# Three more norms summed on GpSimd ahead of one ones-product, and key blocks spread over six PSUM banks

### What does this kernel compute?

```python
def rms_norm_2(x, gain):
    x32 = x.astype(jnp.float32)
    y = x32 * lax.rsqrt(jnp.mean(x32 * x32, axis=-1, keepdims=True) + RMS_EPS)
    return (y * gain.astype(jnp.float32)).astype(x.dtype)

def mla_mixer(h, w_in, q_a_g, w_q_b, kv_a_g, w_kv_b, q_norm_g, k_norm_g, w_out):
    q_lat, kv_lat, k_pe = jnp.split(h @ w_in, [MLA_Q_RANK, MLA_Q_RANK + MLA_KV_RANK], axis=-1)
    q = (rms_norm(q_lat, q_a_g) @ w_q_b).reshape(bsz, L, MLA_HEADS, MLA_QK)
    kv = (rms_norm(kv_lat, kv_a_g) @ w_kv_b).reshape(bsz, L, MLA_HEADS, MLA_NOPE + MLA_V)
...
    q = rms_norm(q, q_norm_g)
    k = rms_norm(k, k_norm_g)
...
# second_block, each layer:
        x = x + rms_norm_2(y, g[1])
        y = memory_cross_attention(rms_norm_2(x, g[2]), mem_n, xa_w_q[layer], xa_w_kv[layer], xa_w_o[layer])
        x = x + rms_norm_2(y, g[3])
        y = swiglu_ffn(rms_norm_2(x, g[4]), ffn_w_gate_up[layer], ffn_w_down[layer])
        x = x + rms_norm_2(y, g[5])
```

### Which lines change?

The norms ahead of the first cross attention (xa0), the first FFN (ffn0) and the stick-breaking mixer (sb) join CHAINED: GpSimd adds their squares between its adds into X, and TensorE makes two products behind the first block in place of five before it and three behind it. The key blocks use six banks, their sums come one block later, and five buffers of squares serve in place of three. The three query latents are computed for 256 columns in place of 272.

```diff
 CHAINED = {"mlp0": 7, "mla": 7, "mlp1": 7, "ml": 7, "mem": 8, "mlo": 7, "xo0": 7, "sbo": 7, "xo1": 7,
+           "xa0": 7, "ffn0": 7, "sb": 7}
...
+            if name == "wk":
+                return banks[(3, 6, 4, 0, 1, 2, 3, 6)[m]]
...
-                    q.wait_ge(*eva[AT["wk", 0, 7]])
+                    q.wait_ge(*eva[AT["wk", 0, 3 + m // 2]])
+            elif name == "wk" and m < 6:
+                if m > 2:
+                    q.wait_ge(*evicted(AT["mlain", 0, m - 3]))
+            elif name == "wk":
+                q.wait_ge(*eva[AT["wk", 0, m - 6]])
...
-            t = q.matmul(SUMS[:, 0:T1], cc("sel2", 14 - 2 * c, 128), SQ[:, c % 3, 0:T1], c == 0, c == 7)
+            t = q.matmul(SUMS[:, 0:T1], cc("sel2", 14 - 2 * c, 128), SQ[:, c % 5, 0:T1], c == 0, c == 7)
...
             xs = hn_chunks("mla")
+            xq = [(h[:, NMETA:T1], l[:, NMETA:T1], w) for h, l, w in xs]
             for n, j in enumerate(LATENT):
-                pe_block(q, "mlain", 0, j, T1, xs)
+                pe_block(q, "mlain", 0, j, T2 if j < 3 else T1, xq if j < 3 else xs)
...
-                if c > 1:
-                    pe_ksum(q, c - 2)
+                if c > 2:
+                    pe_ksum(q, c - 3)
+            pe_ksum(q, 5)
+            pe_query(q, 0)
             pe_ksum(q, 6)
-            pe_query(q, 0)
             pe_ksum(q, 7)
...
-                if c > 2:
-                    q.wait_ge(*ksp[c - 3])
-                q.activation(SQ[:, c % 3, 0:T1], b, ACT.Square).then_inc(*eva(i))
+                if c > 4:
+                    q.wait_ge(*ksp[c - 5])
+                q.activation(SQ[:, c % 5, 0:T1], b, ACT.Square).then_inc(*eva(i))
...
         def pool_post_norm(q, post):
+            chained = NEXT[post] in CHAINED
             for m in (1, 3, 5, 7):
                 d = X[:, m, NMETA:T1]
                 q.wait_ge(*ynorm[post, m])
                 q.wait_ge(*x_before(post, m))
                 q.tt(d, d, Y[:, m, :], ALU.add).then_inc(*xpp(post, m))
+                if chained and m == 1:
+                    pool_chain(q, NEXT[post], 1, T2)
+                elif chained:
+                    pool_chain(q, NEXT[post], m - 1, T2)
+                    if m < 7:
+                        pool_chain(q, NEXT[post], m, T2)
...
-                    pe_rest(q, key, T2)
+                    pe_rest(q, key, T2, rms["mlo"])
...
-                                pe_rest(q, key, T2)
+                                pe_rest(q, key, T2, rms["xo0"])
...
-                    pe_rest(q, "sb", T2)
+                    pe_rest(q, "sb", T2, rms["fd0"])
```

More of the change, by code:

```diff
@@ L101 @@
 PAIRED = ("fd0", "fd1")
-CHAINED = {"mlp0": 7, "mla": 7, "mlp1": 7, "ml": 7, "mem": 8, "mlo": 7, "xo0": 7, "sbo": 7, "xo1": 7}
+CHAINED = {"mlp0": 7, "mla": 7, "mlp1": 7, "ml": 7, "mem": 8, "mlo": 7, "xo0": 7, "sbo": 7, "xo1": 7,
+           "xa0": 7, "ffn0": 7, "sb": 7}
 class Sig:
@@ L1471, in act_lat @@
         def act_lat(q, j):
-            act_part(q, "lat", j, ASH[:, j, 0:T1], ql[:, j, :], use[AT["down0", 2, 7]], evd[AT["mlain", 0, j]],
+            a = NMETA if j < 3 else 0
+            act_part(q, "lat", j, ASH[:, j, a:T1], ql[:, j, a:T1], use[AT["down0", 2, 7]], evd[AT["mlain", 0, j]],
                      scale=cc("qan", j, 1) if j < 3 else cc("kvan", j - 3, 1))
@@ L1480, in act_lat @@
             key, c, s = ("q", j, 5 + j) if j < 3 else ("kv", j - 3, j)
-            q.activation(SQ[:, s, 0:T1], ql[:, j, :], ACT.Square).then_inc(*square(key, c))
+            q.activation(SQ[:, s, a:T1], ql[:, j, a:T1], ACT.Square).then_inc(*square(key, c))
         def act_columns(q, key, c0, n):
@@ L1603, in dve_low_lat @@
             q.wait_ge(*ah["lat", j])
-            q.stt(ASL[:, j, 0:T1], ql[:, j, :], cc("qan", j, 1) if j < 3 else cc("kvan", j - 3, 1),
-                  ASH[:, j, 0:T1].bitcast(F32), ALU.mult, ALU.subtract).then_inc(*al("lat", j))
+            a = NMETA if j < 3 else 0
+            q.stt(ASL[:, j, a:T1], ql[:, j, a:T1], cc("qan", j, 1) if j < 3 else cc("kvan", j - 3, 1),
+                  ASH[:, j, a:T1].bitcast(F32), ALU.mult, ALU.subtract).then_inc(*al("lat", j))
             if j > 2:
@@ L1722, in dve_mla @@
                 if j < 5:
-                    q.tt(ql[:, j, :], b, R, ALU.mult).then_inc(*evd(i))
+                    a = NMETA if j < 3 else 0
+                    q.tt(ql[:, j, a:T1], b[:, 0:T1 - a], R[:, a:T1], ALU.mult).then_inc(*evd(i))
                     dve_low_lat(q, j)
```

### What does the profiler show before the change?

How to read it: one execution, slowest core, us unless ns; L and a number is a source line. 1 busy time by engine, 2 the same in 40 slices (tenths; PEclk the granted TensorE clock), 3 DMA queues, 4 the chain that set the end, 5 groups by cost and what they waited for, 6 DMA issues and landing times.

```text
span 1661.2 us, 32320 instructions
## 1 busy us (share of the span) xinstructions
PE 1620.0 (98%) x12982; PEld 1568.6 (94%) x12982; DVE 1163.1 (70%) x1968; ACT 956.8 (58%) x1746; POOL 363.7 (22%) x336
## 2 busy tenths in 40 slices
PE   7999999999999999999999999999999999999997
PEld 7999989999997899999999999999999998899996
DVE  7999977555577855556786657766687867576666
ACT  7787865544455755554756545544467765454443
POOL 0001012234442222336311102001241121100025
PEclk9999999999999999999999999999999999999999
DMA  5433334555532356556445535555564443445553
GB/s 202 143 125 122 125 123 151 180 172 173 176 99 83 100 168 201 179 183 187 157 134 176 167 111 169 177 180 179 172 195 149 143 147 121 140 131 174 183 181 108
DMA packets 76324, 256.84 MB, mean 155 GB/s; under 512 B 8464, under 2 KB 12688, under 8 KB 76048
## 3 DMA queue, kind: packets, MB, share of 16 engines
q1 hardware_dynamic: 76176, 254.79, 47.9%
HBM read 253.70 MB, written 1.05 MB: 153 GB/s over the span
## 4 chain that ended last, share of the span: by engine, by line
PE 83%; DVE 8%; issue 3%; ACT 3%; POOL 2%; DMA 0%; POOLq 0%; SPq 0%; DVEq 0%; ACTq 0%
PE pb L150 82%; DVE WL L169 2%; PE pb L153 1%; DVE TMP L181 1%; DVE SCR L181 1%; POOL X L169 1%; POOL SQ L169 1%; ACT SCR L159 1%; DVE SCR L169 1%; ACT WH L159 0%; DVE HNL L181 0%; ACT SCR L160 0%; ACT ASH L159 0%; DVE MX L190 0%; ACT L166 0%
## 5 line engine op out<-in xcount | busy, mean ns | idle before, releaser
L169 DVE TENSOR_TENSOR WL<-RAW,WH 128x1024 fp32r<-128x1024 f32 (+4 forms) x514 | 603.5, 1176 | 17.9 <-ACT WH L159 17.6
L159 ACT ACTIVATE WH<-RAW 128x1024 fp32r<-128x1024 f32 (+4 forms) x514 | 506.9, 988 | 147.2 <-PE pb L150 145.6
L150 PE MATMUL pb<-HNH,WH 128*128 128x256 f32 (+1 forms) x1992 | 575.3, 289 | 3.0 <-issue 1.7
L150 PE MATMUL pb<-HNH,WL 128*128 128x256 f32 (+1 forms) x1992 | 565.1, 284 | 0.0
L150 PE MATMUL pb<-HNL,WH 128*128 128x256 f32 (+1 forms) x1992 | 565.0, 284 | 0.0
L150 PE MATMUL pb<-ASH,WH 128*128 128x256 f32 (+2 forms) x1560 | 448.8, 288 | 4.2 <-DVE WL L169 2.1
L150 PE MATMUL pb<-ASH,WL 128*128 128x256 f32 (+2 forms) x1560 | 443.1, 284 | 0.0
L150 PE MATMUL pb<-ASL,WH 128*128 128x256 f32 (+2 forms) x1560 | 442.5, 284 | 0.0
L150 PEld LDWEIGHTS pb<-HNH,WH 128*128 128x128 f32 x1992 | 375.9, 189 | 9.4 <-issue 4.9
L150 PEld LDWEIGHTS pb<-HNH,WL 128*128 128x128 f32 x1992 | 376.3, 189 | 0.0
L150 PEld LDWEIGHTS pb<-HNL,WH 128*128 128x128 f32 x1992 | 374.6, 188 | 1.5
(11 more groups left out here) (165 smaller groups left out, 1786.1 us busy)
## 6 DMA issues: line engine op xcount, KB each, us to landing
RAW<-in_w_gu SPq DMA_DIRECT2D x88, 512.0 KB, 4.1
RAW<-in_w_up SPq DMA_DIRECT2D x64, 512.0 KB, 3.5
RAW<-in_w_down SPq DMA_DIRECT2D x64, 512.0 KB, 3.5
RAW<-in_w_ssd SPq DMA_DIRECT2D x48, 512.0 KB, 3.5
RAW<-in_w_xkv SPq DMA_DIRECT2D x32, 512.0 KB, 3.8
RAW<-in_w_mlin SPq DMA_DIRECT2D x24, 512.0 KB, 3.6
RAW<-in_w_fd SPq DMA_DIRECT2D x32, 384.0 KB, 3.0
RAW<-in_w_sbqkv SPq DMA_DIRECT2D x24, 512.0 KB, 3.6
```

What stands on the lines that cost most here:

```text
L150: return self.eng.matmul(o, l, r, start=start, stop=stop, skip_group_check=skip) if self.eng else Nothing()
L159: return self.eng.activation(o, i, f, bias=bias, scale=scale)
L169: return self.eng.tensor_tensor(o, a, b, op) if self.eng else Nothing()
```

### What were the times without the change?

| | |
|---|---|
| time, median of 3 runs | 1663.4 us (1661.94 to 1663.54) |
| the profiled execution, its own time / span | 1663.03 / 1661.2 us |
| granted TensorE clock, mean | 0.996 |
| busy: PE, DVE, ACT, POOL | 98%, 70%, 58%, 22% |
| chain that ended last | PE 83%, DVE 8%, ACT 3%, issue 3%, POOL 2% |

### What happened to the run time?

The kernel needs nearly the same time, 0.31% more.

The changed kernel takes 1668.24 us (median of 8 runs, 1666.88 to 1668.58) against 1663.01 us for the kernel before: ratio 1.0031, 95% interval 1.0022 to 1.0040. It is slower by about 5.2 us. The spans of the two traces, 1665.2 and 1661.2 us, show 4.0 of it.

A forecast was written before the change was run, and what follows sets the result against it. TensorE was taken to set the end, so only its own work and last wait in each stage count. Terms 2.3 + 0.4 - 0.5 + 1.0 + 0.5 = 3.7 us off 1663.4 gave 1659.7 us, between 1656.5 and 1663.0.

The forecast's parts named there:

- two chain adds of 1.20 us must now fit between: Stick-breaking mixer's norm: GpSimd's squares adds between chunks 5 and 7 make chunk 7 1.3 us late, about 0.5 us lost.
- A second term: Where the change acts, TensorE was said to hardly stop except among the key blocks; no clock loss was counted.
- FFN and mixer: Norms there: FFN's low part was wanted just before it lands anyway, about 0.4 us gained; mixer about 0.5 us lost.
- First cross attention: Its norm: stage could start 2.32 us sooner, some 0.4 us lost to chunk 7's low part, 2.3 us gain stays.
- Keys and query latents: Key blocks: 1.0 us gained of 2.8 us TensorE idle; three query blocks: 16 of 272 columns fewer, 0.5 us gained.
- The strongest way to the other side: All three norms: GpSimd delays odd chunks 1.5 to 2 us each, keys give nothing, about 1667.5 us; no chance given.

### Why was the prediction wrong?

- **The main cause, which the prediction did not have: GpSimd's adds of squares hold up VectorE, and VectorE paces the stages in which the norms are made.** Each 128x256 add costs VectorE about 0.48 us: an instruction that takes 0.47 us alone takes 0.95 beside one. Six adds moved the last low part of the FFN's norm (the low-order part of its inputs, which VectorE makes) 2.87 us later, TensorE waited for it, and its clock fell to 1.2 GHz for most of the six microseconds from 1036 us on (granted 0.52, before 1.00). From the last low part to the end of the products behind the FFN's first block TensorE took 2.79 us, where it had taken 2.01 with one product of 0.46 us more: an estimate of 1.2 us for the lower clock. Cutting the adds from 256 columns to 8, with the same queues, waits and count of instructions, brought the kernel from 1668.24 to 1660.02 us.
- **The step that failed** was pricing GpSimd's chain by its own time and its place in the queue ("two chain adds of 1.20 us must now fit between"), with VectorE's durations left as they were. In the changed kernel GpSimd's adds into X waited for VectorE each time (0.76 us idle in the FFN, at least 0.36 in the mixer); its queue was not the limit there. The 1.20 us was itself a time beside VectorE's splits; an add of squares that VectorE did not hold up took 0.75 us.
- **A second term was put at nothing:** that TensorE, without the five products ahead of the FFN's first block, would stand idle inside it and lose clock. With the adds cut to 8 columns the FFN's low parts came as early as before (12.35 us after the first odd add, before 12.31), yet the stretch took 15.10 us in place of 14.32: TensorE waited 0.47 and 0.97 us and was granted 0.77 of its clock. With five idle products put back in their place as well it took 13.90 us at a clock of 1.00, a gain of 0.42 us, as forecast.
- **The hint lay in the trace of the kernel before.** The making of a low part had two lengths there, the long one beside GpSimd's add into X at 1029.53 (0.85 us). Timeline of VectorE, kernel before:

```profile
1028.59 0.47 DVE L181 SCALAR_TENSOR_TENSOR HNL<-X,cp,HNH 128x256 fp32r<-128x256 f32 x1
1028.98 0.47 DVE L181 SCALAR_TENSOR_TENSOR SCR<-SCR,cp,Rbuf 128x256 f32<-128x256 f32 x1
1029.38 0.41 DVE L169 TENSOR_TENSOR X<-X,SCR 128x256 f32<-128x256 f32 x1
1029.71 0.96 DVE L181 SCALAR_TENSOR_TENSOR HNL<-X,cp,HNH 128x256 fp32r<-128x256 f32 x1
```

  VectorE was also back to back from 1028.19 us to the last low part: there was no slack to take the adds.
- The Trainium skill, "SBUF — State Buffer", section "Who interferes with whom", states: "A DVE instruction with two SBUF inputs contends with a GpSimd instruction that reads SBUF". The trace agrees: the slowed instructions read two SBUF tensors, at 0.95 against 0.47 us. That a read port is what they share is the page's; the runs show only that their times add up when they overlap.
- **FFN and mixer:** forecast a gain of 0.4 us and a loss of 0.5; measured from the first odd add to the end of the products, losses of 3.65 and 2.9 us. For the mixer the prediction put the last odd chunk 1.3 us late; its own terms (an add of 0.84 and two of 1.20 us in a gap of 2.39) give 0.85, and how 1.3 comes is not said. Measured from the first odd add, it came 2.0 us later.
- **First cross attention:** forecast 2.3 us, measured 1.1. The place of the products was read rightly: with GpSimd's adds cut to 8 columns it gave 2.05 us. Here VectorE had idle time between its weight splits (over 1 us at a time) that took up part of the adds: the last low part came 0.94 us later, against 2.87 in the FFN, so this norm still gained.
- **Keys and query latents:** forecast 1.5 us, 1.0 for the key blocks and 0.5 for the query blocks. With the three norms put back as before the kernel took 1661.61 us, 1.8 us less (interval 0.2 to 3.3). In its trace the stages gave 1.0 us: 0.5 up to the first key block, where the query blocks lie, as forecast, and 0.5 behind it, half of what was forecast for the key blocks. TensorE's wait for ScalarE's squares fell there from 2.4 to 0.3 us (470 to 522 us), as it was meant to, but a wait of 2.2 us for VectorE's low weight parts came in its place; the prediction had ScalarE end the stage.
- **The strongest way to the other side** was said to be GpSimd holding back the odd chunks, about 1667.5 us. That its time came close to 1668.24 is luck, since its mechanism is not what happened: the chunks came late through VectorE, odd and even alike, and the keys did gain.

### What carries over to other kernels?

Before work goes to GpSimd, look in the timeline for VectorE instructions that show two lengths, and see whether the long ones lie beside GpSimd's; then charge each moved instruction to VectorE as well, wherever VectorE is back to back. Work taken from TensorE ahead of a wait brings only what the wait leaves, and the idle time may cost clock afterwards. Split a change by stage: here the key and query blocks (-1.0 us in the trace) and one norm of three gained, and two norms lost more than all of it.

### What did the runs show of the hardware?

GpSimd's add and VectorE's instruction do not run at full speed side by side: their times add up as if they took turns. In the FFN's norm two adds of squares took 2.54 us together, where one that VectorE did not hold up took 0.75, and the two VectorE instructions beside them took 0.95 and 0.94 in place of 0.47. Even an add of 8 columns, 0.20 us where it did not wait, can wait: two of them took 1.54 us beside VectorE. TensorE, with waits of 2.25 and 0.59 us inside one block, was granted 0.52 of its clock from 1036 to 1042 us, and two products took 1.91 us in place of 1.03. With the adds cut to 8 columns waits of 0.47 and 0.97 us were followed by a granted clock of 0.77.
